# Delta rule in the first three groups: even columns by one transpose a head, w products by keys times state, filling steps moved

## What was changed

In all groups but the last, the even columns of TT of both blocks lie side by side, and one transpose a head replaces a matmul with the identity for each block. The correction by w is no longer formed as a matrix: once the state S is there, the keys are multiplied by it (two products of 256 columns, one for each key head), VectorE adds the result, scaled by -beta exp(gc), into the values vb, and TT times vb gives the new values. GpSimd's scaled keys kbe are then made in the last group only. Three buffers get other places. The filling of the middle groups changes in many places; the late part has four places in place of three.

```diff
-    Ec = at("Ec", 8 * 64, W0 + 10)[:, :].rearrange("p (n f) -> p n f", n=8)
+    Ec = at("Ec", 8 * 64, W0 + 10)[:, :].rearrange("p (h b f) -> p h b f", h=GH, b=TB)
...
-        FULL_GROUP = ((8, 12, 16, 20, 22, 25, 29, 32), ((34, 36), (38, 40), (42, 44), (46, 48), (50, 53), (56, 58)), (61, 63, 64))
-        FILLED = (((8, 13, 16, 20, 23, 28, 29, 31), ((32, 33), (34, 36), (37, 39), (39, 41), (41, 43), (43, 44)), (46, 47, 48)),
+        FULL_GROUP = ((8, 13, 18, 22, 24, 27, 31, 34), ((36, 38), (40, 42), (44, 46), (48, 50), (52, 54), (56, 58)), (60, 61, 63, 64))
+        FILLED = (((8, 13, 16, 20, 23, 28, 29, 31), ((32, 33), (34, 36), (37, 39), (39, 41), (41, 43), (43, 44)), (45, 46, 47, 48)),
                   FULL_GROUP, FULL_GROUP,
-                  ((8, 12, 16, 20, 22, 24, 30, 32), ((32, 32),) * 6, (32, 32, 32)))
+                  ((8, 12, 16, 20, 22, 24, 30, 32), ((32, 32),) * 6, (32,) * 4))
...
-                scaled(g, 2, kbe, ebeta, 1)
+                if g == GROUPS - 1:
+                    scaled(g, 2, kbe, ebeta, 1)
...
+                        if g < GROUPS - 1:
+                            dve.wait_ge(sem("kS_or_wT_psum"), g + 1)
+                            for h in range(GH):
+                                col = VH + g * GH + h
+                                i = dve.scalar_tensor_tensor(out=vb[:, GH + h, :], in0=bank[4][:, h * P:(h + 1) * P],
+                                                             scalar=ebeta[:, col:col + 1], in1=vb[:, GH + h, :],
+                                                             op0=ALU.mult, op1=ALU.add)
+                            i.then_inc(sem("less_kS_or_wT_ready"), 1)
...
                         for h in (2 * q, 2 * q + 1):
+                            if lv < LEVELS - 1 and g < GROUPS - 1:
+                                i = pe.transpose(bank[q][:, h % 2 * P:(h % 2 + 1) * P],
+                                                 Ec[:, h, :, :].rearrange("p b f -> p (b f)"), ident)
+                                continue
...
                 new_values(0)
-                pe.wait_ge(sem("scaled"), 3 * g + 3)
-                for h in range(GH):
-                    i = pe.matmul(bank[4][:, h * P:(h + 1) * P], kbe[:, h, :], TT[:, 4 + h, :], start=True, stop=True)
-                i.then_inc(sem("wT_psum"), 1)
+                if g < GROUPS - 1:
+                    pe.wait_ge(sem("scaled"), 2 * g + 2)
+                else:
...
                 filling_late(0)
 
                 for b in range(TB):
                     if b:
                         filling_late(1)
-                        pe.wait_ge(sem("wT_ready"), g + 1)
                         pe.wait_ge(sem("S_ready"), g + 1)
+                        if g < GROUPS - 1:
+                            for kh in range(2):
+                                i = pe.matmul(bank[4][:, kh * 256:(kh + 1) * 256], qkT[:, 6 + kh, :], S[:, 2 * kh:2 * kh + 2, :],
+                                              start=True, stop=True)
+                            i.then_inc(sem("kS_or_wT_psum"), 1)
+                            filling_late(2)
+                        pe.wait_ge(sem("less_kS_or_wT_ready"), g + 1)
                         new_values(1)
-                        filling_late(2)
+                        filling_late(3)
```

More of the change, by code:

```diff
@@ L146, in four_heads @@
         return at(name, GH * P, W0 + kb)[:, :].rearrange("p (n f) -> p n f", n=GH)
-    kbe, qdec = four_heads("kbe", 0), four_heads("qdec", 4)
+    kbe, qdec = four_heads("kbe", 70), four_heads("qdec", 4)
     oall = [at(f"oall{n}", TB * 512, W0 + 12 + 4 * n)[:, :].rearrange("p (b d) -> p b d", b=TB) for n in range(2)]
@@ L161, in trunk @@
     gm = eight("gm", 68)
-    Ac = [at(f"Ac{n}", 8 * 64, W0 + kb)[:, :].rearrange("p (n f) -> p n f", n=8) for n, kb in enumerate((52, 54))]
-    Ec = at("Ec", 8 * 64, W0 + 10)[:, :].rearrange("p (n f) -> p n f", n=8)
+    Ac = [at(f"Ac{n}", 8 * 64, W0 + kb)[:, :].rearrange("p (n f) -> p n f", n=8) for n, kb in enumerate((0, 34))]
+    Ec = at("Ec", 8 * 64, W0 + 10)[:, :].rearrange("p (h b f) -> p h b f", h=GH, b=TB)
     Tc = at("Tc", GH * P, W0 + 8)[:, :].rearrange("p (h f) -> p h f", h=GH)
@@ L905, in _ @@
                                 n_ = slice(4 * b + 2 * q, 4 * b + 2 * q + 2)
-                                i = act.copy(of_blocks(Ec[:, n_, :], lv, None), of_blocks(TT[:, n_, :], lv, 0))
+                                i = act.copy(of_blocks(Ec[:, 2 * q:2 * q + 2, b, :], lv, None), of_blocks(TT[:, n_, :], lv, 0))
                             i.then_inc(sem("Ec_ready"), 1)
@@ L918, in _ @@
                     act.copy(vnew, bank[2].rearrange("p (h d) -> p h d", h=GH)).then_inc(sem("v_ready"), 1)
[L919 to L922, removed]
+                    if b:
                         ahead(9)
+                    elif g == GROUPS - 1:
+                        act.wait_ge(sem("kS_or_wT_psum"), g + 1)
+                        act.copy(wT, four(4)).then_inc(sem("less_kS_or_wT_ready"), 1)
                     act.wait_ge(sem("o_psum"), g * TB + b + 1)
@@ L1924, in _ @@
                 filling(5)
-                pe.wait_ge(sem("scaled"), 3 * g + 1)
+                pe.wait_ge(sem("scaled"), 2 * g + 1)
                 for h in range(GH):
@@ L1957, in _ @@
                         for h in (2 * q, 2 * q + 1):
+                            if lv < LEVELS - 1 and g < GROUPS - 1:
+                                i = pe.transpose(bank[q][:, h % 2 * P:(h % 2 + 1) * P],
+                                                 Ec[:, h, :, :].rearrange("p b f -> p (b f)"), ident)
+                                continue
                             for b in range(TB):
                                 i = pe.matmul(bank[q][64 * b:64 * b + 64, h % 2 * P:(h % 2 + 1) * P],
-                                              (Ec if lv < LEVELS - 1 else TT)[:, 4 * b + h, 0:64], ident, start=True, stop=True)
+                                              Ec[:, h, b, :] if lv < LEVELS - 1 else TT[:, 4 * b + h, 0:64], ident,
+                                              start=True, stop=True)
                         i.then_inc(sem("T_psum"), 1)
@@ L1977, in new_values @@
                         m = 4 * b + h
-                        i = pe.matmul(o_, TT[:, m, :], vb[:, m, :], start=True, stop=b == 0)
-                        if b:
+                        with_w = b == 1 and g == GROUPS - 1
+                        i = pe.matmul(o_, TT[:, m, :], vb[:, m, :], start=True, stop=not with_w)
+                        if with_w:
                             i = pe.matmul(o_, wT[:, h, :], S[:, h, :], start=False, stop=True)
@@ L1985, in _ @@
                 new_values(0)
-                pe.wait_ge(sem("scaled"), 3 * g + 3)
-                for h in range(GH):
-                    i = pe.matmul(bank[4][:, h * P:(h + 1) * P], kbe[:, h, :], TT[:, 4 + h, :], start=True, stop=True)
-                i.then_inc(sem("wT_psum"), 1)
+                if g < GROUPS - 1:
+                    pe.wait_ge(sem("scaled"), 2 * g + 2)
+                else:
+                    pe.wait_ge(sem("scaled"), 2 * g + 3)
+                    for h in range(GH):
+                        i = pe.matmul(bank[4][:, h * P:(h + 1) * P], kbe[:, h, :], TT[:, 4 + h, :], start=True, stop=True)
+                    i.then_inc(sem("kS_or_wT_psum"), 1)
                 filling_late(0)
```

## The computation

```python
a_low = where(strict, einsum('bhnid,bhnjd->bhnij', k_beta, k) * decay, 0)
t_inv = triangular_solve(eye + a_low, eye)          # inverse of a unit lower triangle
u = t_inv @ (v * beta)
w = t_inv @ (k_beta * exp(gc))
...
def step(state, inp):
    v_new = u_n - w_n @ state
    o_n = q_n @ state + a_n @ v_new
    state = state * exp(gl_n) + kt_n.T @ v_new
```

## Where the time went without the edit

| what | value |
|---|---|
| time, median of 3 runs | 1534.98 us (1532.93 to 1536.0) |
| the profiled execution | 1534.69 us, span 1532.8 us |
| TensorE busy | 1505.0 us, 98% |
| VectorE, ScalarE, GpSimd busy | 542.2, 374.1, 166.0 us |
| even-column products in a middle group (L1959), five levels | 5.2 us busy in 80 records |
| the chain that ended last | PE 90%, DVE 6%, the rest 1% or less |

### Its profile

One profiled execution on the slowest core, in us unless ns is written; L12 is line 12 of the kernel. 1 busy time (PEld: TensorE's weight loads), 2 busy tenths in 40 slices (PEclk: granted clock), 3 DMA queues, 4 the chain that ended last, 5 costly groups with the idle time before them and its releaser, 6 DMA issues.

```text
span 1532.8 us, 35034 instructions
## 1 busy us (share of the span) xinstructions
PE 1505.0 (98%) x15687; PEld 891.9 (58%) x15687; DVE 542.2 (35%) x763; ACT 374.1 (24%) x597; POOL 166.0 (11%) x170
## 2 busy tenths in 40 slices
PE   9999999999999998999999999999999999999997
PEld 7878888878777787734444345344344344444444
DVE  5755554585958575502022022021021101210221
ACT  5553344565646463201000000000000000000000
POOL 0100000133424233001000000010010010010000
PEclk9999999999999999999999999999999999999998
DMA  9337555533141305589999999999999999999991
GB/s 347 106 116 258 180 193 186 198 133 116 57 156 64 111 16 205 210 325 416 419 417 420 411 416 420 407 416 420 403 419 420 408 420 420 402 420 418 410 420 56
DMA packets 113099, 450.40 MB, mean 294 GB/s; under 512 B 11136, under 2 KB 42400, under 8 KB 82240
## 3 DMA queue, kind: packets, MB, share of 16 engines
q1 hardware_dynamic: 109424, 437.10, 72.8%
q0 software_dynamic: 3536, 11.14, 1.9%
HBM read 440.87 MB, written 7.34 MB: 292 GB/s over the span
## 4 chain that ended last, share of the span: by engine, by line
PE 90%; DVE 6%; ACT 1%; POOL 1%; DMA 1%; issue 1%; SPq 0%; POOLq 0%; DVEq 0%; ACTq 0%
PE banks L2053 38%; PE banks L2068 19%; PE banks L1535 8%; PE banks L1537 8%; PE banks L1536 8%; DVE cvall L1222 3%; PE banks L1969 2%; PE banks L1959 1%; PE banks L1950 1%; DVE wlo L1021 1%; DMA raw<-in_attn_w_qkv_dram 1%; PE banks L2007 1%; PE banks L1658 1%; PE banks L1978 0%; PE banks L1921 0%
## 5 line engine op out<-in xcount | busy, mean ns | idle before, releaser
L2053 PE MATMUL banks<-ring,xg 128*32 128x512 f32 (+1 forms) x6144 | 581.1, 539 | 0.0
L2053 PEld LDWEIGHTS banks<-ring,xg 128*32 128x32 f32 x6144 | 198.8, 110 | 369.8 <-issue 367.1
L2068 PE MATMUL banks<-ring,ehT 128*32 128x256 f32 x5376 | 293.0, 379 | 0.0
L1358 DVE TENSOR_TENSOR ehid<-banks,esil 64x1536 f32<-64x1536 f32 (+1 forms) x32 | 81.0, 2530 | 564.9 <-ACT esil L946 564.4
L2068 PEld LDWEIGHTS banks<-ring,ehT 128*32 128x32 f32 x5376 | 174.6, 110 | 120.0 <-issue 7.4
L946 ACT ACTIVATE esil<-banks 64x1536 f32<-64x1536 f32 (+1 forms) x32 | 39.4, 1276 | 698.1 <-PE banks L2053 698.1
L1021 DVE TENSOR_TENSOR wlo<-raw,whi 128x2048 fp32r<-128x2048 f32 x74 | 173.5, 2345 | 78.0 <-ACT whi L696 77.9
L1535 PE MATMUL banks<-whi,xhi 128*128 128x512 f32 x448 | 182.4, 407 | 3.1 <-DVE xlo L1113 1.9
L1537 PE MATMUL banks<-whi,xlo 128*128 128x512 f32 x448 | 175.3, 391 | 0.0
L1536 PE MATMUL banks<-wlo,xhi 128*128 128x512 f32 x448 | 174.8, 390 | 0.0
L696 ACT CAST whi<-raw 128x2048 fp32r<-128x2048 f32 x74 | 141.1, 1907 | 46.8 <-PE banks L1537 42.3
(11 more groups left out here) (315 smaller groups left out, 1222.0 us busy)
## 6 DMA issues: line engine op xcount, KB each, us to landing
ring<-in_moe_w_down_dram SPq DMA_DIRECT2D x112, 1024.0 KB, 10.8
ring<-in_moe_w_gate_dram SPq DMA_DIRECT2D x64, 1024.0 KB, 11.0
ring<-in_moe_w_up_dram SPq DMA_DIRECT2D x64, 1024.0 KB, 12.0
ring<-in_moe_w_gate_dram SPq DMA_DIRECT2D x64, 768.0 KB, 8.2
ring<-in_moe_w_up_dram SPq DMA_DIRECT2D x64, 768.0 KB, 9.8
raw<-in_dn_w_in_dram SPq DMA_DIRECT2D x16, 1024.0 KB, 5.1
raw<-in_ffn_w_gate_dram SPq DMA_DIRECT2D x22, 512.0 KB, 4.1
raw<-in_ffn_w_up_dram SPq DMA_DIRECT2D x22, 512.0 KB, 5.4
```

Of the source, the lines that this page charges most:

```text
L1358: i = dve.tensor_tensor(ehid[64 * s:64 * s + 64, 0:TILES * n_].rearrange("p (t k j) -> p t k j", t=TILES, k=k_), by_row(products, s), by_r ...
L2053: p_ = pe.matmul(bank[3 * s + t][TILE * q:TILE * (q + 1), 0:n_], xg[:, t, k, :], w[q // 2][:, s, q % 2, :], start=k == 0, stop=k == KT - 1)
L2068: i = pe.matmul(token_tile(6, t, q, 256), ehT[c][:, h_:h_ + TILE], w[:, at_:at_ + 256], start=c == 0 and m == 0 and k == 0 and t % 2 == 0, ...
```

## Expected

TensorE was taken to bound the delta-rule groups. Savings of 2.2 + 2 x 3.6 us less losses of 2 x 3.3 us gave 2.8 us at best; less a little for a new wait, 1533.0 us, range 1528.5 to 1538.5.

## Timing with the edit

Run time went up by 1.2%.

The changed kernel took 1552.24 us (median of 4 runs, 1551.93 to 1552.81) beside 1535.3 us before: a ratio of 1.0118, 95% interval 1.0106 to 1.013. It became 17 us slower.

What follows compares the result with a forecast made beforehand.

Steps and rivals of the forecast that it cites:

- TensorE bounds the middle groups: Middle delta-rule groups: TensorE runs chain and filling back to back with short waits, so its savings or losses move the end.
- four transposes take 0.40 us: Each of five levels: they replace sixteen records of 0.98 us, 0.58 us less; 2.9 us a group.
- the first group keeps 2.2 us: First group, little filling: it waits for VectorE and ScalarE instead and keeps about 2.2 us; middle groups gain 3.6 each.
- the first output step, step 17: Middle groups' filling: waits for z ahead of decay products; TensorE idles about 3.9 us, some 3.3 us lost a group.
- the sum: First group's 2.2 us plus 2 x 3.6 saved, less 2 x 3.3 lost in middle groups: 2.8 us off at best.
- this fall: TensorE's clock drops behind the idle 3.9 us: two falls of 2.5 to 3.5 us, ending at about 1538.5 us.
- the likeliest case: Whole kernel: no clear change, 1533.0 us; chance 0.44 of staying within 0.2%.

## Afterwards

### Why the prediction was wrong

The main cause: in each of the two middle groups the filling was put two steps forward. (A filling step is three matmuls of 128x512 that TensorE takes between the links of a group's chain, 64 steps in a middle group.) By that four steps came ahead of what feeds them: step 17 waits for z, a projection that ScalarE takes out of PSUM, step 33 for a newly split panel of weights, and steps 49 and 53 for a bank whose content VectorE still has to add. With nothing but the old numbers of steps put back in the front and in the levels, the changed kernel took 1527.77 us, 0.45% below the kernel before (0.9955, interval 0.9939 to 0.9972); with the new numbers alone in the old kernel it took 1556.28 us. A middle group grew from 77.8 us to 91.1 and 89.8 by them.

- That TensorE bounds the middle groups and that what it loses there moves the end: right. The groups' 19.3 us and the time's 17 us go together.
- That four transposes take 0.40 us in place of 0.98 us: they take 0.41 us; but the product ahead of them came out 0.1 us longer, so a level gave 0.47 us where 0.58 us were forecast, and a middle group 3.0 us where 3.6 us were.
- That the first group keeps 2.2 us: it kept 0.8 us. With little filling the copies of ScalarE and VectorE end the levels' waits (0.2 to 0.5 us), and the corrected values, 1.13 us on VectorE, are new in that chain. The forecast had both as a deduction and took it too small.
- That the first output step, step 17, now waits for z ahead of the decay products and leaves TensorE idle 3.9 us in each middle group: right, 3.84 us in the trace. Its price was too small. With steps 17 and 18 alone ahead, the kernel took 1540.58 us, and a middle group 6.0 us more than with all steps put back, where 3.3 us stood in the sum. (The sum's own terms, 3.9 us less 1 us and another 0.6 us, make 3.5 us.) Of the 6.0 us, 0.7 us is a wait for split weights, and 1.7 us the fall of the clock behind the gap, so that 3.6 us are left for what the sum counted. In the changed kernel steps 17 and 18 took 2.70 us, and the decay products started at 406.34 us where 405.0 was forecast. With the gap filled by matmuls that nobody reads the clock stayed, and the groups were 1.4 to 1.6 us shorter. The forecast knew of this fall, but left it out of the likeliest case, and two falls of 2.5 to 3.5 us on top of its 1533.0 us make 1538 to 1540 us, for the most part beyond the 1538.5 us at which it ended the range. A fall cost 1.7 us in the changed kernel and 3.4 us with the new numbers of steps in the old kernel.
- The step that failed: the forecast followed one boundary, step 17, and took the other places as shifted at no cost. With steps 17 and 18 alone put back behind the decay products, the kernel still took 1543.06 us, its groups 8.0 us too long: 2.5 us for the low half of the weights at step 33, two waits of 1.2 us for VectorE's adding of outputs, at steps 49 and 53, and two more falls of the clock at 1.7 us, 8.3 us by these rows. In the front the old places ended at steps 16 and 32, the ends of panels, and the new ones lie across both; at steps 49 and 53 the new places come straight behind a product whose result VectorE takes before it makes the add.

Either term alone carries the time out of the range: 1540.58 us with the early wait for z, 1543.06 us with the other three waits. The forecast had the first at little over half its size and the second at nothing.

The sum closes by rows of the traces: the middle groups stand 25.3 us above those with the old numbers of steps put back. The waits for z, split weights and outputs (17.3 us) and the time at the low clock (8.5 us) make 25.8 us, and the shorter waits of these groups for other copies fell from 1.3 to 0.6 us, which leaves 25.1 us.

### What to carry to other kernels

Filling steps are not uniform: the one that opens a new panel or a bank has a wait of its own, and in an engine that works in order, work behind it waits too. When places are moved, go through every boundary that changes sides. The producers' places could be moved with them, which no run here tried: the splits and the adds on VectorE kept theirs. Try new products and a new schedule apart: here the new products, with the old places in the front and in the levels, made the kernel 0.45% faster, and the schedule hid it.

### What the runs showed of the hardware

In the changed kernel TensorE's clock fell not only behind gaps of 3.8 us but also behind one of 2.5 us, and in the 450 to 455 us window behind a gap of 1.19 us that stood among short products. The length of the gap alone does not tell: behind the 2.51 us gap of the third group (up to 518.00 us) the clock stayed at 1.00, and with the new numbers of steps in the old kernel, where the same gaps stood, it fell behind the two of 3.8 us alone. What decides was not tested. While it was low, two matmuls of a step started 0.42 us apart (405.06 and 405.48 in after), which for 512 columns is 1.2 columns a nanosecond; at 1.00 six of them took 1.40 us (404.81 to 406.21 in the kernel before), 2.2 columns a nanosecond. The Trainium skill says in "TensorE: Matmul & The Clock Gate", section "What's actually happening", that there are two levels, 1.2 and 2.4 GHz; the low starts agree, and the others come somewhat below the upper level. Each of the five falls in the changed kernel cost 1.7 us, each of the two with the new numbers of steps in the old kernel 3.4 us. With steps 17 and 18 alone ahead, matmuls that nobody reads, put into the gap, gave back 1.4 to 1.6 us a group.
